# Two context tiles moved from the end of a ten-tile projection to its fourth and seventh places

## What was changed

A table gives the order of the tiles: the context tiles stand at the fourth and seventh place. Counts of latent tiles (`lats`) replace the tile number where only latent tiles have a step. All odd places use the second x buffer, which is moved to the place of the values of the last two latent tiles. The context tile's projection is cut into halves with the next tile's transposes between them. The Fourier tables and pairs come behind the tenth place; `kernels` on VectorE comes behind the rotation; the load of the first queries stands ahead of the last two stores; in phase B the keys are waited for at the second score, not the third.

```diff
-        v_at = nc.sbuf_base + TL * NKV * 2 * HD * 4
+        v_at = nc.sbuf_base + (TL - 2) * NKV * 2 * HD * 4
...
+    ORDER = (0, 1, 2, TL, 3, 4, TL + 1, 5, 6, 7)
+
     def lat(n):
-        return n < TL
+        return ORDER[n] < TL
+
+    def lats(n):
+
+        return sum(lat(m) for m in range(n))
 
     def xbuf(n):
 
-        return x_odd if n % 2 and lat(n) else xt
+        return x_odd if n % 2 else xt
...
             for n in range(TS + 2):
-                if n == TL:
+                if n == TS:
                     tables()
-                for i in range(3) if n < TL else ():
-                    load(4 * n + i)
-                if 0 < n <= TL:
-                    row_store(n - 1)
-                if n >= 2:
-                    store(n - 2)
-                if n == TL + 1:
-
-                    sp.wait_ge(s["k_out"], 64 * TL)
-                    sp.wait_ge(s["q_out"], 32 * TL)
+                for i in range(3) if n < TS and lat(n) else ():
+                    load(4 * lats(n) + i)
+                if 0 < n <= TS and lat(n - 1):
+                    row_store(lats(n - 1))
+                if n == TS:
+
+                    sp.wait_ge(s["q_out"], 32 * lats(TS - 2))
                     sp.wait_ge(s["pj0"], TL)
...
-                if n < TL:
-                    load(4 * n + 3)
+                if n >= 2:
+                    store(n - 2)
+                if n < TS and lat(n):
+                    load(4 * lats(n) + 3)
...
             for n in range(1, TS + 2):
-                if n == TL:
+                if n == TS:
                     pairs()
                 if n <= TS:
                     values(n - 1)
...
-                if n < TL:
-                    modulation(n, 0)
+                if n < TS and lat(n):
+                    modulation(lats(n), 0)
+                if n <= TS:
+                    sums(n - 1)
+                if n < TS and lat(n):
+                    modulation(lats(n), 1)
+                if n <= TS:
+                    rotate(n - 1)
                 if n == TS:
                     kernels()
-                if n <= TS:
-                    sums(n - 1)
-                if n < TL:
-                    modulation(n, 1)
-                if n <= TS:
-                    rotate(n - 1)
                 if n + 1 < TS:
                     low(n + 1)
...
             for n in range(TS):
                 if not lat(n):
-                    project(n, 2)
-                    if n + 1 < TS:
-                        turn(n + 1, 0)
-                        turn(n + 1, 1)
+                    project(n, 2, range(KD // 2))
+                    turn(n + 1, 0)
+                    turn(n + 1, 1)
+                    project(n, 2, range(KD // 2, KD))
                 else:
                     project(n, 1)
                     if n == 1:
                         row(0)
-                    turn(n + 1, 0)
+                    if n + 1 < TS:
+                        turn(n + 1, 0)
                     project(n, 0)
-                    turn(n + 1, 1)
+                    if n + 1 < TS:
+                        turn(n + 1, 1)
                     project(n, 2)
                     if n > 0:
-                        row(n)
+                        row(lats(n))
                 if n >= 1:
                     queries(n - 1)
...
-                            if isinstance(t, int) and t == 0 and n == 2:
+                            if isinstance(t, int) and t == 0 and n == 1:
                                 pe.wait_ge(k_out, 64 * TS)
```

More of the change, by code:

```diff
@@ L212, in nc_phase_a @@
     XT, PJ, QT, MB = 0, 2, 5, 7
+    ORDER = (0, 1, 2, TL, 3, 4, TL + 1, 5, 6, 7)
     def lat(n):
-        return n < TL
+        return ORDER[n] < TL
+    def lats(n):
+        return sum(lat(m) for m in range(n))
     def xbuf(n):
-        return x_odd if n % 2 and lat(n) else xt
+        return x_odd if n % 2 else xt
     def qt_count(n):
-        return 2 * min(n, TL) + max(n - TL, 0)
+        return n + lats(n)
     def w_parts(c):
@@ L266, in store @@
                     if lat(n):
-                        sp.dma_start(q_d[n].rearrange("(j b) d n -> b d j n", b=2)[par],
+                        sp.dma_start(q_d[ORDER[n]].rearrange("(j b) d n -> b d j n", b=2)[par],
                                      qst[rows_, 0:6, :, :].rearrange("p j a n -> p j (a n)").bitcast(F32)).then_inc(s["q_out"], 16)
                     for h in range(2):
-                        sp.dma_start(ks[h * HD:(h + 1) * HD, par:NKV:2, n * P:(n + 1) * P].bitcast(F32), qst[rows_, 6:8, h, :].bitcast(F32)).then_inc(s["k_out"], 16)
+                        sp.dma_start(ks[h * HD:(h + 1) * HD, par:NKV:2, ORDER[n] * P:(ORDER[n] + 1) * P].bitcast(F32), qst[rows_, 6:8, h, :].bitcast(F32)).then_inc(s["k_out"], 16)
             def tables():
@@ L349, in load_x @@
             def load_x(n):
-                after(act, s["xT_done"], 2 * (n - 1) if n <= TL else 2 * n)
-                act.dma_start(xbuf(n)[:, :], x_d[n] if lat(n) else ctx_d[n - TL]).then_inc(x_in[n % 2], 16)
+                after(act, s["xT_done"], 2 * (n - 1))
+                act.dma_start(xbuf(n)[:, :], x_d[ORDER[n]] if lat(n) else ctx_d[ORDER[n] - TL]).then_inc(x_in[n % 2], 16)
             def square(n):
@@ L389, in out1 @@
             def out1(n):
-                act.wait_ge(s["pj1"], n + 1)
+                act.wait_ge(s["pj1"], lats(n) + 1)
                 after(act, s["g_done"], n)
@@ L395, in out0 @@
             def out0(n):
-                act.wait_ge(s["pj0"], n + 1)
-                act.activation(f_tok[:, n, :], psum[:, PJ, 0:FW], ACT.Copy)
+                act.wait_ge(s["pj0"], lats(n) + 1)
+                act.activation(f_tok[:, ORDER[n], :], psum[:, PJ, 0:FW], ACT.Copy)
                 act.activation(prj[:, 0:256], psum[:, PJ, FW:UC], ACT.Copy).then_inc(s["ev0"], 1)
@@ L401, in out2 @@
                 act.wait_ge(s["pj2"], n + 1)
-                if n == TL:
-                    act.wait_ge(s["xT_done"], 2 * TL)
+                if ORDER[n] == TL - 2:
+                    act.wait_ge(s["xT_done"], 2 * TS)
                 if not lat(n):
@@ L407, in out2 @@
                 act.activation(prj[:, QW:QK], psum[:, PJ + 2, 0:KW], ACT.Copy)
-                act.activation(vs[:, n, :, 0, :], psum[:, PJ + 2, KW:2 * KW].rearrange("p (h d) -> p h d", d=HD), ACT.Copy).then_inc(s["ev2"], 1)
+                act.activation(vs[:, ORDER[n], :, 0, :], psum[:, PJ + 2, KW:2 * KW].rearrange("p (h d) -> p h d", d=HD), ACT.Copy).then_inc(s["ev2"], 1)
             def queries(n):
                 after(act, s["k_out"], 64 * n)
-                after(act, s["q_out"], 32 * min(n, TL))
+                after(act, s["q_out"], 32 * lats(n))
                 for b in range(0 if lat(n) else 1, 2):
@@ L457, in _ @@
                     out2(n - 1)
-                if 1 < n <= TL:
-                    row(n - 1)
+                if 1 < n <= TS and lat(n - 1):
+                    row(lats(n - 1))
                 if 1 < n + 1 < TS and n > 0:
@@ L475, in _ @@
                     turn(n + 1, 1)
-                    if n + 3 <= TL:
+                    if n + 3 < TS:
                         load_x(n + 3)
-                    if n + 1 == TL:
-                        load_x(TL + 1)
                     high(n + 1)
@@ L507, in values @@
                 dve.wait_ge(s["ev2"], n + 1)
-                dve.tensor_tensor(vs[:, n, :, 1, :], hv(psum[:, PJ + 2, KW:2 * KW]), vs[:, n, :, 0, :].bitcast(F32), ALU.subtract).then_inc(s["v_done"], 1)
+                dve.tensor_tensor(vs[:, ORDER[n], :, 1, :], hv(psum[:, PJ + 2, KW:2 * KW]), vs[:, ORDER[n], :, 0, :].bitcast(F32), ALU.subtract).then_inc(s["v_done"], 1)
             def scaled(n):
@@ L533, in rotate @@
                 link(ins)
-                t = n
+                t = ORDER[n]
                 if t == 0:
@@ L667, in turn, with project @@
                 i.then_inc(s["xT_done"], 1)
-            def project(n, c):
+            def project(n, c, part=range(KD)):
                 if c == 2 and not lat(n) or c == 1:
                     pe.wait_ge(s["hl_done"], n + 1)
-                after(pe, s[("ev0", "ev1", "v_done")[c]], n)
+                after(pe, s[("ev0", "ev1", "v_done")[c]], n if c == 2 else lats(n))
                 if n == 0:
@@ L676, in project @@
                         pe.wait_ge(s["c_row_done"], len(ON_PE))
-                for k in range(KD):
+                for k in part:
                     for x_, w_ in ((h_hi, w_hi), (h_hi, w_lo), (h_lo, w_hi)):
@@ L680, in project @@
                                       stop=(k == KD - 1 and x_ is h_lo))
-                i.then_inc(s[f"pj{c}"], 1)
+                if part[-1] == KD - 1:
+                    i.then_inc(s[f"pj{c}"], 1)
             def queries(n):
```

## The program it belongs to

```python
hx = modulate(x, norm_mix_g, sh1, sc1)       # latent, 1024 tokens
hc = modulate(ctx, norm_mix_g, csh1, csc1)   # context, 256 tokens
fx, qx, kx, vx = split_projection(hx @ w_in)
_,  _,  kc, vc = split_projection(hc @ w_in)
qx, kx = axial_rope(heads(qx, 12, q_norm_g), row, col), axial_rope(heads(kx, 4, k_norm_g), row, col)
kc = heads(kc, 4, k_norm_g)                  # no rotation
attn_x = latent_attention(qx, kx, vx, kc, vc)
four_x = fourier_mix(fx, w_four)             # needs all latent tokens
x = x + g1 * (concat([four_x, attn_x]) @ w_out)
x = x + g2 * expert_choice_ffn(modulate(x, norm_ffn_g, sh2, sc2), w_router, w_gate, w_up, w_down)
return rms_norm(x, final_norm_g)
```

## Where the time went without the edit

| what | value |
|---|---|
| time, median of 3 runs | 1982.06 us (1981.98 to 1985.96) |
| profiled execution: span | 1980.8 us |
| its busy time: PE, DVE, ACT, POOL | 1846.7, 1589.9, 1297.2, 315.4 us |
| PE busy, 180 to 200 us / 200 to 210 / 210 to 220 / 220 to 230 | 19.77 of 20 / 6.26 / 6.63 / 8.99 of 10 |
| granted clock in the same four stretches | 1.00 / 0.92 / 0.84 / 0.73 |
| all waits of PE for the rotation (`a_qkn`), 60 to 300 us | 7.7 us, 6 of them, the longest 4.4 |

### One profiled run, no edit

One profiled execution on the slowest core, in us unless ns is written; L12 is line 12 of the kernel. 1 busy time (PEld: TensorE's weight loads), 2 busy tenths in 40 slices (PEclk: granted clock), 3 DMA queues, 4 the chain that ended last, 5 costly groups with the idle time before them and its releaser, 6 DMA issues.

```text
span 1980.8 us, 27893 instructions
## 1 busy us (share of the span) xinstructions
PE 1846.7 (93%) x8691; PEld 1455.5 (73%) x8691; DVE 1589.9 (80%) x1971; ACT 1297.2 (65%) x1921; POOL 315.4 (16%) x305
## 2 busy tenths in 40 slices
PE   6999789999999999459999999999999999999995
PEld 3777666766776676248888888888888888888884
DVE  5887567867776676569998999899989989998986
ACT  4444366866676676237777777777777777777774
POOL 0343231211111111221100110011101001110113
PEclk8999899999999999669999999999999999999998
DMA  9566470110111010359999999999999999999996
GB/s 373 159 175 176 129 211 23 61 64 15 49 64 45 29 53 32 138 191 410 386 378 400 384 383 369 402 388 374 389 393 385 375 385 397 381 373 400 381 371 252
DMA packets 108034, 512.28 MB, mean 259 GB/s; under 512 B 12064, under 2 KB 36040, under 8 KB 57296
## 3 DMA queue, kind: packets, MB, share of 16 engines
q1 hardware_dynamic: 101792, 489.11, 65.2%
q0 software_dynamic: 4752, 17.30, 3.3%
q10 hardware_dynamic: 1440, 5.24, 0.7%
HBM read 481.71 MB, written 27.28 MB: 257 GB/s over the span
## 4 chain that ended last, share of the span: by engine, by line
PE 55%; DVE 2%; DMA 0%; issue 0%; ACT 0%; POOL 0%; POOLq 0%
PE banks L1645 35%; PE banks L1670 18%; PE banks L1657 1%; PE banks L1626 1%; DVE topi L1507 1%; DVE top L1505 1%; DVE cand L1508 1%; DVE raw L1600 0%; DMA xe<-h_scratch,icol 0%; DMA out<-raw 0%; DVE ysc L1567 0%; DVE ysc L1607 0%; ACT d_hi L1470 0%; POOL out L1430 0%; DVE x_lo L1533 0%
## 5 line engine op out<-in xcount | busy, mean ns | idle before, releaser
L1539 DVE TENSOR_TENSOR w_lo<-raw,w_hi 128x2048 fp32r<-128x2048 f32 x252 | 565.9, 2287 | 72.2 <-ACT w_hi L1448 72.2
L1448 ACT ACTIVATE w_hi<-raw 128x2048 fp32r<-128x2048 f32 x256 | 470.5, 1920 | 9.6 <-DMA raw<-in_w_exp 9.6
L1645 PE MATMUL banks<-w_hi,x_hi 128*128 128x512 f32 x1024 | 405.5, 396 | 1.4 <-DVE x_lo L1533 1.4
L1645 PE MATMUL banks<-w_hi,x_lo 128*128 128x512 f32 x1024 | 400.1, 391 | 0.0
L1645 PE MATMUL banks<-w_lo,x_hi 128*128 128x512 f32 x1024 | 399.5, 390 | 0.0
L1547 DVE TENSOR_TENSOR d_lo<-raw,d_hi 128x1024 fp32r<-128x1024 f32 x256 | 296.3, 1218 | 1.5 <-ACT d_hi L1470 1.4
L1470 ACT ACTIVATE d_hi<-raw 128x1024 fp32r<-128x1024 f32 x256 | 258.1, 1061 | 47.2 <-DMA raw<-in_w_exp 33.2
L1005 ACT ACTIVATE pth<-banks 128x384 fp32r<-128x384 f32 x320 | 157.3, 492 | 121.8 <-PE banks L1208 114.9
L1072 DVE TENSOR_TENSOR ptl<-banks,pth 128x384 fp32r<-128x384 f32 x320 | 177.4, 554 | 63.9 <-ACT pth L1005 57.0
L1645 PEld LDWEIGHTS banks<-w_hi,x_lo 128*128 128x128 f32 x1024 | 192.7, 188 | 40.8
L1645 PEld LDWEIGHTS banks<-w_hi,x_hi 128*128 128x128 f32 x1024 | 193.0, 188 | 39.8 <-DVE x_lo L1533 1.8
(11 more groups left out here) (219 smaller groups left out, 2759.6 us busy)
## 6 DMA issues: line engine op xcount, KB each, us to landing
raw<-in_w_exp SPq DMA_DIRECT2D x384, 1024.0 KB, 7.9
a_ring<-in_w_mod SPq DMA_DIRECT2D x32, 512.0 KB, 5.2
qt<-q_scratch SPq DMA_DIRECT2D x64, 192.0 KB, 3.4
a_slot<-in_w_mod SPq DMA_DIRECT2D x8, 1024.0 KB, 13.8
a_w_raw<-in_w_in SPq DMA_DIRECT2D x3, 2048.0 KB, 29.3
q_scratch<-a_qst SPq DMA_DIRECT2D x16, 384.0 KB, 3.9
xr<-in_x SPq DMA_DIRECT2D x8, 512.0 KB, 4.3
acc_scratch<-x SPq DMA_DIRECT2D x8, 512.0 KB, 2.6
```

The source lines that it names most:

```text
L1448: act.activation(w_hi[which][c][:, :], raw[which][c][:, :], ACT.Copy).then_inc(s["hi_done"], 1)
L1539: dve.tensor_tensor(w_lo[which][c][:, :], raw[which][c][:, :], w_hi[which][c][:, :].bitcast(F32), ALU.subtract).then_inc(s["lo_done"], 1)
L1645: i = pe.matmul(psum[:, 2 * (j % 2) + which, :], x_[par][:, k, :], w_, start=(k == 0 and w_ is hi and x_ is x_hi), stop=(k == KD - 1 and x ...
```

## A guess before measuring

It took TensorE as nearly always busy, waiting only around context tiles for VectorE's chain through the rotation. Spectrum some 8.5 us later, plus about 2.3 and 1 at the end, made 11 to 12 us: 1993 us, range 1985 to 1999.

## Measured

The edit hardly moved the run time (+0.47%).

The changed kernel takes 1993.63 us (1992.69 to 1994.63), the kernel before 1982.02 us beside it. The ratio is 1.0047 (95% interval 1.0035 to 1.0059). It is slower. The profiled execution has a span of 1991.1 us, 10.3 more than before. In the rounds of the experiments the kernel before took 1984.57 and 1985.02 us, so runs of different rounds are compared by their ratios to the kernel before, measured beside each of them.

A forecast was written before the change was run, and what follows sets the result against it.

The forecast's parts named there:

- The main cause: Middle context slots: each context tile behind a latent one makes TensorE wait out that tile's rotation, so both slots pay.
- The slots: Projection slots up to the spectrum: longer chain plus slow clock less smaller waits, about 7 us more in all.
- the chain of two slots: Two middle context slots: each costs the queries-to-next-low-half chain, 2 x 14.5 = 29 us against 24.2.
- the clock after two waits: TensorE after the two context-slot waits: the clock comes back late, 3 us added.
- smaller waits in the slots behind: Slots behind the two context slots: smaller waits there, 1 us taken off.
- The pairs of the Fourier part: Between the last projection and the spectrum: pairs formerly done earlier now stand there, 1.5 us more.
- The end: Behind the spectrum, latent tile last: eight transposes for two, twice the splits, two stores of queries; about 2.3 us more.
- the wait for the keys: Start of attention: the second score now waits for the last keys, about 1 us more.
- the two additional issues of queries: Behind the last, latent tile: two stores of queries at 0.63 us of issue, within the end's 2.3 us.
- The prediction's other side: Middle slots: TensorE does not wait out the rotation, two context tiles cost 2 x 8 us, kernel about 1975 us; faster: 0.08.

## Review

### Why the prediction was right, and which of its sizes were off

**The main cause is as forecast.** A context tile brings TensorE only 24 matmuls, and at the end of its slot come the transposes of the tile before, which need that tile's rotation on VectorE. Behind a latent tile these transposes start only some 15 us after its projection (102.55 to 117.81 us, 157.24 to 172.49), when the rotation is done, and TensorE stands still for part of that time. With both context tiles at the end that was paid once, since the second stood behind another context tile; in the middle it was paid twice: waits of 6.18 and 6.80 us, and 30.4 us for the two slots against 24.4. With the two tiles put side by side in the middle, one wait went and the kernel's ratio to the one before fell from 1.0047 to 1.0011; the first score of the attention came 7.3 us earlier. With the order and the places of the Fourier tables and pairs put back, the kernel took 1983.21 us, a ratio of 0.9997 (0.9988 to 1.0007). And with the order kept but the transposes moved behind the next slot's first matmuls, the next input's low half ahead of the rotation, and a load of weights ahead of the stores, both waits went and the kernel took 1978.01 us, ratio 0.9963. Without the move of the load it was 1988.87 us, ratio 1.0020. So what costs is the transposes at the end of a slot too short to hide a rotation. Whether the new places are then better than the old ones is not shown: in the kernel before, VectorE waits 2.9 to 4.3 us for the same load in each latent slot, and no run moves the load there.

**The slots were predicted at about 7 us more: 5 for the chain of two slots, 3 for the clock after two waits, less 1 for smaller waits in the slots behind; they came to 3.6 us.** The two context slots cost 6.0 us more. Of the places alone the cost there is larger: with the order undone and the pairs left late, the two slots took 21.4 us, 9.0 less than now. Before the change the pairs stood ahead of the last latent tile's values on VectorE, and TensorE waited 2.96 us for these. The clock did fall after each wait: the second wait ended at 172.49, and the granted clock from 170 to 180 us is 0.66. After the first wait the timeline of TensorE in the changed kernel has these matmuls:

```profile
120.43 0.63 PE L682 MATMUL banks<-a_w_hi,a_h_lo 128*128 128x512 f32 x1
120.86 0.63 PE L682 MATMUL banks<-a_w_hi,a_h_hi 128*128 128x512 f32 x1
...
124.16 0.39 PE L682 MATMUL banks<-a_w_lo,a_h_hi 128*128 128x512 f32 x1
124.38 0.39 PE L682 MATMUL banks<-a_w_hi,a_h_lo 128*128 128x512 f32 x1
```

The first pair starts 0.43 us apart, the second 0.22: the lower and the higher of the clock's two levels, 1.2 and 2.4 GHz. From 119.43 to 122.99 eight matmuls were issued where the higher level takes 8 x 0.227 = 1.8 us, so 1.7 us were lost; after the second wait it is as much (eight matmuls from 174.11 to 177.66). So the 3 us were about right, 3.4 by this count, though they were drawn from a wrong reading: the 24 matmuls of the second context tile before took 6.9 us (222.63 to 229.51), not 6.4. The Trainium skill, "TensorE: Matmul & The Clock Gate", section "Wait — 56ns, not 53.3ns?", gives 426.7 ns from start to start at 512 columns for the lower level and 215.7 for the higher; the trace agrees with the first and is some 10 ns above the second.

The term that was sized wrong is the 1 us taken off. The five latent slots got shorter by 2.35 us in all in spite of the slow clock, so some 5.8 us were saved in them. The last place has no next tile to transpose (two transpositions of 0.60 us), and the slots behind context tiles transpose 2 blocks instead of 8 (0.44 against 1.09 us). The waits for the rotation in the five slots are 1.5 us, 2.8 before. And before, VectorE set the pace even where no wait is listed: in the fifth slot the next low half ended at 142.78 + 1.22 = 144.00 us and the next projection started at 144.05; in the second slot behind a context tile it now ends at 157.05, 2 us ahead of the projection at 159.03. What each of these gave was not measured singly. The clock and the smaller waits together should have been a saving of 2.35 us, not 2 us more.

**The pairs of the Fourier part, which now stand between the last projection and the spectra, were predicted at 1.5 us; that stretch grew by 1.63 us.** That is right, but partly for another reason: the two additions of the pairs took 3.98 us on VectorE instead of 2.29, beside GpSimd's squares, as told in the last section.

**The end was predicted at 2.3 us and 1 us for the wait for the keys; it is 4.15 us and 0.35 us.** With a latent tile last, the way from its queries to the first score is 9.01 us in all four kernels that end so, and 4.85 to 4.86 us in the three that end with a context tile. The splits of eight blocks instead of two take some 1.1 us of it, the issues of stores 5.62 against 2.54 us. The prediction counted the two additional issues of queries at 0.63 us; it did not see that the four issues of keys between them take 4.25 us instead of 2.54. In both kernels the first score starts 0.7 us after the last of these issues ends (258.78 and 249.04). The 0.35 us lie between the first score and ScalarE's table load (5.54 us against 5.19). The earlier wait for the keys is little of it: the second score starts 1.04 us after the first, 0.99 before, and the third 2.06 us, 1.85 before.

**That the sum came out so near is in part luck, since the sizes erred in opposite ways.** The slots and spectra were 3 us below the forecast (8.5 against 5.6, with the start's 0.3), the end 1.2 above it. The profiles are 10.3 us apart, the medians 11.6, and the forecast was 11 to 12. The prediction's other side, 1975 us if TensorE did not wait in the middle slots, takes only the 8 us of these slots off and leaves out the 4.8 us that its sum adds for the pairs and the end; with them it would be about 1979.

### What to carry to other kernels

Before a short tile is moved between long ones to fill a hole at the end, ask what its slot has to hide: here the chain of the tile before, 15 us, against some 7 us of matrix work. Two short tiles side by side pay for that chain once, apart they pay twice; or the dependent transposes are put behind the next long tile's first products. Then look at what VectorE waits for in the next slot: here it was a load queued behind stores, which had been hidden and now held TensorE up until it was moved too. Ask too what the tile that now comes last leaves for the end: its stores are issued in the open.

### What the runs showed of the hardware that was not expected

The issue of a store depends on what is issued around it. Four stores of keys in a row take SyncE 2.54 us, 0.63 each; with a store of queries ahead of each two the same four take 2.12 + 2.13 us, 1.06 each.

The two additions of the pairs take 2.29 us before and 3.98 us in the changed kernel. In the first case GpSimd's squares start behind the first addition, in the second with it. So it is in the other runs: 2.29 us with the order alone undone and with the weights loaded first, where the squares start before the pairs by 20 us or behind their first addition; 3.77 to 3.99 us in the other three, where the squares start at most 1.2 us ahead of them. The squares of the changed kernel's ninth and tenth place, in the timeline of GpSimd:

```profile
212.71 1.89 POOL L334 TENSOR_TENSOR a_sq<-a_prj 128x1024 f32<-128x1024 f32 x1 [7.29 <-ACT vs L413]
...
232.84 2.96 POOL L334 TENSOR_TENSOR a_sq<-a_prj 128x1024 f32<-128x1024 f32 x1 [8.53 <-DVE a_qkn L548]
```

The pairs, in the timeline of DVE:

```profile
232.89 3.98 DVE L607 TENSOR_TENSOR f_pm<-f_tok 128x1024 f32<-128x1024 f32 x2
```

The first addition takes 1.16 us as before, the second 2.91: it ends at 236.87, 1.07 us after the squares, about one addition's length. The squares are longer as well. At 139.45, 158.08, 194.07 and 212.71 us, where no VectorE operation with two inputs from SBUF runs beside them, they take 1.89 us; here they take 1.07 us more, again about one addition. With the order and the tables put back, the squares start 1.2 us ahead of the pairs, and the long addition is the first, 2.63 us; it ends 1.08 us after the squares, and the second takes 1.21:

```profile
204.37 2.74 POOL L334 TENSOR_TENSOR a_sq<-a_prj 128x1024 f32<-128x1024 f32 x1 [1.01 <-DVE a_qkn L548]
```

```profile
205.56 3.77 DVE L607 TENSOR_TENSOR f_pm<-f_tok 128x1024 f32<-128x1024 f32 x2
```

So the records read as if the two engines took turns by whole instructions: first addition, squares, second addition in the changed kernel, squares and then both additions in the other. The Trainium skill, "SBUF — State Buffer", section "SBUF: two separate sides", says that VectorE operations with two SBUF inputs and GpSimd operations that read SBUF share a pair of ports, that whichever starts first has it for the whole instruction, and that the other "fully blocks". Both traces agree with it. Only the start of the squares in the changed kernel does not fit, 0.05 us ahead of the first addition, and spans on GpSimd are rough.

A load queued behind stores is late by them. With the transposes left to the next slot, SyncE issued a piece of the modulation's weights at 128.12 us, behind 5.65 us of stores that had themselves waited for the transposes; with the load put ahead of the stores it was issued at 124.50 us, and VectorE's wait for it fell from 6.58 to 0.95 us. With that one load moved, on top of the later transposes, the kernel's ratio to the one before fell from 1.0020 to 0.9963.
